# A transformer kernel's feed-forward stages: gate and shift rows summed and broadcast by GpSimd instead of TensorE

**Profile.** The page is one execution under the profiler, slowest core; times in us unless marked ns, Lnnn a source line. Parts: engine busy times, 40 slices in busy tenths (PEclk is TensorE's granted clock), DMA queues, the critical chain, the costliest instruction groups (busy, mean ns, idle before and its releaser), DMA issues.

```text
span 2724.3 us, 34156 instructions
## 1 busy us (share of the span) xinstructions
PE 2656.0 (97%) x13951; PEld 2219.1 (81%) x13951; DVE 1981.2 (73%) x2243; ACT 1299.1 (48%) x1451; POOL 0.8 (0%) x6
## 2 busy tenths in 40 slices
PE   6999999999999999999999999899999999998998
PEld 3888877888888877788888899778888889987887
DVE  4767887877768878877877767677787786856754
ACT  2444565544434566544544534554454454445443
POOL 0000000000000000000000000000000000000000
PEclk8999999999999999999999999999999999999999
DMA  7876864677687864677777758437768767763752
GB/s 278 290 287 218 301 211 166 228 261 253 243 290 249 295 225 157 209 260 260 239 261 243 259 197 287 160 126 275 263 212 284 248 242 245 241 205 112 239 201 92
DMA packets 324595, 634.21 MB, mean 233 GB/s; under 512 B 12370, under 2 KB 92434, under 8 KB 324440
## 3 DMA queue, kind: packets, MB, share of 16 engines
q1 hardware_dynamic: 311904, 620.78, 66.4%
q10 hardware_dynamic: 12536, 11.25, 1.5%
HBM read 630.88 MB, written 8.97 MB: 235 GB/s over the span
## 4 chain that ended last, share of the span: by engine, by line
PE 86%; DVE 9%; ACT 2%; issue 1%; DMA 1%; ACTq 0%; DVEq 0%; SPq 0%
PE bank L1465 19%; PE bank L1467 19%; PE bank L1466 19%; PE acc L1465 8%; PE acc L1467 8%; PE acc L1466 7%; DVE w_both L970 3%; PE bank L1574 1%; PE bank L1526 1%; DVE softmax L1179 1%; PE bank L1719 1%; DVE x L1033 1%; PE acc L1702 1%; DVE w_extra L970 1%; DVE work L1031 1%
## 5 line engine op out<-in xcount | busy, mean ns | idle before, releaser
L970 DVE TENSOR_TENSOR w_both<-raw,w_both 128x2048 fp32r<-128x2048 f32 x412 | 941.4, 2289 | 492.2 <-ACT w_both L549 491.3
L549 ACT ACTIVATE w_both<-raw 128x2048 fp32r<-128x2048 f32 x412 | 786.2, 1912 | 525.5 <-PE bank L1467 326.1
L1465 PE MATMUL bank<-w_both,h 128*128 128x512 f32 (+1 forms) x2016 | 773.7, 384 | 2.1 <-DVE w_both L970 1.8
L1467 PE MATMUL bank<-w_both,h 128*128 128x512 f32 (+1 forms) x2016 | 759.3, 377 | 0.0
L1466 PE MATMUL bank<-w_both,h 128*128 128x512 f32 (+1 forms) x2016 | 758.5, 376 | 0.0
L1465 PEld LDWEIGHTS bank<-w_both,h 128*128 128x128 f32 x2016 | 380.3, 189 | 75.1 <-issue 4.4
L1467 PEld LDWEIGHTS bank<-w_both,h 128*128 128x128 f32 x2016 | 379.9, 188 | 70.8
L1466 PEld LDWEIGHTS bank<-w_both,h 128*128 128x128 f32 x2016 | 380.5, 189 | 66.4 <-issue 1.0
L1004 DVE SCALAR_TENSOR_TENSOR ada_sum<-raw,c_act,ada_sum 128x512 f32<-128x512 f32 x476 | 357.5, 751 | 14.1
L1465 PE MATMUL acc<-w_both,y 128*128 128x512 f32 x896 | 356.4, 398 | 0.9 <-DVE softmax L1179 0.9
L1467 PE MATMUL acc<-w_both,y 128*128 128x512 f32 x896 | 349.5, 390 | 0.0
(11 more groups left out here) (196 smaller groups left out, 2355.3 us busy)
## 6 DMA issues: line engine op xcount, KB each, us to landing
raw<-in_w_ada_all SPq DMA_DIRECT2D x136, 1024.0 KB, 5.3
raw<-in_w_in SPq DMA_DIRECT2D x128, 1024.0 KB, 5.6
raw<-in_ffn_gate_all SPq DMA_DIRECT2D x88, 1024.0 KB, 5.2
raw<-in_ffn_up_all SPq DMA_DIRECT2D x88, 1024.0 KB, 5.4
raw<-in_ffn_down_all SPq DMA_DIRECT2D x88, 1024.0 KB, 5.0
raw<-in_w_branch SPq DMA_DIRECT2D x12, 1024.0 KB, 7.2
raw<-in_w_out SPq DMA_DIRECT2D x8, 1024.0 KB, 5.1
raw<-in_w_conv_out SPq DMA_DIRECT2D x8, 1024.0 KB, 4.9
```

Source lines behind the costliest of these rows:

```text
L549: activate(halves_of[n][0], src, ACT.Copy).then_inc(high_ready.sem, 1)
L970: tensor(halves_of[n][1], raw_of("unit", s, k, 0)[0], halves_of[n][0].bitcast(F32), ALU.subtract).then_inc(low_ready.sem, 1)
L1465: mm(dst, a_h, b_h, start=start, stop=False, skip_group_check=True)
L1467: return mm(dst, a_l, b_h, start=False, stop=True, skip_group_check=True)
```

**Timings so far.**

| what | value |
|---|---|
| median time of 3 runs | 2726.28 us (2724.70 to 2727.91) |
| time of the profiled execution | 2726.13 us, span 2724.3 us |
| granted TensorE clock, mean | 0.995 |
| TensorE matmul (PE) busy | 2656.0 us, 97% |
| VectorE (DVE) busy | 1981.2 us, 73% |
| ScalarE (ACT) busy | 1299.1 us, 48% |
| GpSimd (POOL) busy | 0.8 us, 6 instructions |
| chain that ended last, by engine | PE 86%, DVE 9%, ACT 2% |
| HBM traffic | 235 GB/s over the span |

**Reference program.**

```python
c_act = jax.nn.silu(c)
for l in range(DEPTH):
    mod = (c_act @ w_ada[l] + b_ada[l]).reshape(B, N_MOD, D_MODEL)
    h = modulate(rms_norm(x, norm_gain[l, 0]), mod[:, 0], mod[:, 1])
    x = x + 0.5 * mod[:, 2][:, None, :] * swiglu(h, ffn_w_gate[l, 0], ffn_w_up[l, 0], ffn_w_down[l, 0])
    h = modulate(rms_norm(x, norm_gain[l, 1]), mod[:, 3], mod[:, 4])
    x = x + mod[:, 5][:, None, :] * hybrid_mixer(h, ...)
    h = modulate(rms_norm(x, norm_gain[l, 2]), mod[:, 6], mod[:, 7])
    x = x + 0.5 * mod[:, 8][:, None, :] * swiglu(h, ffn_w_gate[l, 1], ffn_w_up[l, 1], ffn_w_down[l, 1])

def modulate(h, shift, scale):
    return h * (1 + scale[:, None, :]) + shift[:, None, :]
def swiglu(h, w_gate, w_up, w_down):
    return (jax.nn.silu(h @ w_gate) * (h @ w_up)) @ w_down
```

**Patch.** Feed-forward stages no longer handle their pairs 0 to 3 (gate, shift) on TensorE. GpSimd reduces `ada_sum` over the partitions into one row (`row_in_bias`), which is what then frees `ada_sum` (`ada_used`), and broadcasts the row into its half of `gate_all` or `shift_all`. The scale pairs 4 and 5 stay on TensorE, pair 4 split as before. Mixer stages are unchanged. The matmul units' wait for the copy out of `bank[1]` is dropped.

```diff
--- before.py
+++ after.py
@@ -100,13 +100,14 @@
              "a": ((4, 5), (7, 9), (11, 13), (15, 17), (20, 22), (24, 26)),
              "b": ((4, 5), (8, 10), (14, 16), (26, 28), (30, 32), (34, 36))}
 
-ADA_AT = {"f": {7: 0, 12: 1, 17: 2, 22: 3, 27: 4, 31: 5},
+
+ADA_AT = {"f": {27: 4, 31: 5},
           "a": {4: 0, 8: 1, 12: 2, 16: 3, 19: 4, 29: 5},
           "b": {5: 0, 9: 1, 15: 2, 28: 3, 32: 4, 36: 5}}
 
 
 
-SPLIT = {"f": (0, 1, 2, 3, 4), "a": (1, 2, 3), "b": (0, 1, 2, 3, 4, 5)}
+SPLIT = {"f": (4,), "a": (1, 2, 3), "b": (0, 1, 2, 3, 4, 5)}
 
 QKG, POOLS, CONVW, CVEC, PARAMS = 0, 8, 16, 64, 80
 ID, UPTO, ONES, CAUSAL, CONSTS = 0, 128, 256, 384, 640
@@ -161,6 +162,7 @@
         bias_at = -(-nc.sbuf_base // 32) * 32
         bias_t = sb("bias_t", [P, 2, 768])
         ada_in_bias = nc.alloc_sbuf_tensor_at("ada_in_bias", [P, 2, 512], F32R, offset=bias_at)
+        row_in_bias = nc.alloc_sbuf_tensor_at("row_in_bias", [P, 512], F32, offset=bias_at + 4 * 1024)
         ada_in_y = nc.alloc_sbuf_tensor_at("ada_in_y", [P, 2, 512], F32R, offset=y_at + 4 * 2 * S * 4)
         const = sb("const", [P, CONSTS])
         params = sb("params", [P, PARAMS])
@@ -296,8 +298,8 @@
         seed_landed = signal("seed_landed", 6 * 16, 6 * 16, 6 * 16)
         ada_part = signal("ada_part", 6 * 8, 6 * 8, 6 * 8)
         ada_used = signal("ada_used", 6, 6, 6)
-        ada_high_ready = signal("ada_high_ready", 5, 3, 6)
-        ada_split = signal("ada_split", 5, 3, 6)
+        ada_high_ready = signal("ada_high_ready", 1, 3, 6)
+        ada_split = signal("ada_split", 1, 3, 6)
         mod_ready = signal("mod_ready", 6, 6, 6, 4)
         gain_landed = signal("gain_landed", 16, 16, 16, 16)
 
@@ -946,6 +948,25 @@
         def _(pool):
             pool.memset(eps[:, :], EPS).then_inc(zeros_ready.sem, 1)
             pool.memset(seed[:, :], 0.0).then_inc(zeros_ready.sem, 1)
+            for s, kind in enumerate(STAGES):
+                if kind != "f":
+                    continue
+                for p in range(min(4, len(ada_pairs(s)))):
+                    pool.wait_ge(ada_part.sem, ada_part.at(s, 8 * p + 8))
+                    if p:
+                        pool.wait_ge(mod_ready.sem, mod_ready.at(s, p))
+                    pool.tensor_reduce(row_in_bias[0:1, :], ada_sum[:, :], mybir.AxisListType.C, ALU.add
+                                       ).then_inc(ada_used.sem, 1)
+                    pool.wait_ge(ada_used.sem, ada_used.at(s, p + 1))
+                    if p == 0 and s:
+                        pool.wait_ge(x_ready.sem, x_ready.at(s - 1, 4))
+                    elif p == 0:
+                        pool.wait_ge(first_done.sem, 4)
+                    elif p == 2:
+                        pool.wait_ge(normed.sem, normed.at(s, 4))
+                    dst = gate_all if p < 2 else shift_all
+                    pool.partition_broadcast(dst[:, 512 * (p % 2):512 * (p % 2) + 512], row_in_bias[0:1, :]
+                                             ).then_inc(mod_ready.sem, 1)
 
 
         @block.vector
@@ -1558,8 +1579,6 @@
                 def gate(n, tt, part):
                     if n and part == 0:
                         pe.wait_ge(silu_ready.sem, silu_ready.at(s, 2 * (n - 1) + tt + 1))
-                        if tt == 1:
-                            mod_wait(s, sum(k < GATE[n] for k in ADA_AT["f"]))
                     block_unit(s, GATE[n] + part, tt, bank[tt][:, 0:BLOCKS[n]], part, PARTS[n], n == 0)
 
                 def up(n, tt, part, first=0, end=None):
```

**After the run.** The kernel now needs 47.9% more time.

| | before | after |
|---|---|---|
| median | 2726.47 us (4 runs) | 4034.47 us (4 runs, 4027.3 to 4037.6) |
| ratio | | 1.479, 95% interval 1.477 to 1.482 |
| span of the profiled execution | 2724.3 us | 4035.6 us |
| PE busy | 2656.0 us (97%) | 2722.6 us (67%) |
| DVE busy | 1981.2 us (73%) | 3279.1 us (81%) |

A forecast was written before the change was run, and what follows sets the result against it. TensorE (97% busy) sets the feed-forward pace, with waits for GpSimd's 60 us reductions added: seven stages lose 1,127 us, the last 32, minus 14 for matmuls, +1,145 us. Forecast 3,870 us, range 3,600 to 4,150.

The forecast's parts named there:

- The reduction's length: GpSimd's reduction of ada_sum in feed-forward stages: between 0.525 and 67 us, taken as 60 us, near the top.
- upper bound: GpSimd's reduction with partitions taken one after another: 128 times the 0.525 us fill, 67 us.
- one link: Feed-forward stages: VectorE may begin pair p+1's sums in ada_sum only when GpSimd's reduction of pair p has ended.
- The last stage: Last feed-forward stage: only a first wait of 46 us, partly hidden, plus 5 us of sums and conversions: 32 us lost.
- The other seven stages: Each feed-forward stage but the last: 32 us at the first wait, then three of 43 us, 161 us lost.
- The saving: TensorE in feed-forward stages: 60 matmuls removed at 0.227 us each, about 14 us off the path.
- The subtractions and copies taken from VectorE and ScalarE: VectorE's 30 subtractions and ScalarE's 60 copies, removed, lie off TensorE's path and count nothing.
- The broadcasts hide: GpSimd's broadcasts of the reduced row in feed-forward stages add nothing to the time.

**Why the prediction was right in sum, and where a step missed.**

The forecast was 3,870 us, the measured time 4,034.5 us (from 2,726.5): the direction and the size were right, within the range of 3,600 to 4,150, with 1,145 us forecast as the loss and 1,308 measured. The main cause is the partition reduction on GpSimd: 30 of them at 56.8 us each (the median), in a place that had 13.5 us to spare (the prediction read 13.6). With the reductions replaced by a copy of one row and all else kept, the kernel took 2715.3 us, 10.5 us less than before, so the rest of the change adds no time in sum.

**The reduction's length: right in value, wrong in its reason.** The prediction had one GpSimd row, a fill of 128x512 in 0.525 us, and took 128 times that as an upper bound, as if the partitions were gone through one after another; it settled on 60 us. Measured were 56.8. But with 64 partitions instead of 128 it stayed at 56.7 us, and with 256 columns instead of 512 it fell to 28.5 us: the cost is 0.111 us a column, the same for 64 and 128 partitions. That a bound worked out from partitions taken in turn lay close to the measured value was luck. The Trainium skill (GPSIMD Engine Reference, "Cross-partition — where GPSIMD wins") has 247.7 us for 128x2048; a quarter is 61.9 us by estimate, and the trace has 56.8, 8% less.

**How the reduction reaches the path: half of it missed.** The prediction knew one link, that the next pair's sums must wait until `ada_sum` has been reduced. In the changed kernel that wait is only 197.5 us in all. What fills the time is that VectorE's conversion (raw minus high part, both in SBUF) takes 45.4 to 49.6 us instead of 2.3 when it starts inside a reduction. In the kernel before, with 16 reductions of a constant tile added (two in each feed-forward stage) and no sum waiting for them, the time rose by 645 us, 40 us for each: the hold alone is enough. With the changed kernel's conversions in these stages written by an instruction with one SBUF input, the hold disappeared and the kernel still took 3985.6 us, with 1,399.5 us of waiting for `ada_sum`: the link alone is enough too. The two overlap in time, which is why the sum by one of them came near. The Trainium skill (SBUF — State Buffer, "Who interferes with whom") states that a VectorE instruction with two SBUF inputs contends with a GpSimd instruction that reads SBUF, that the ports they share are an exclusive lock, and that the order of issue decides who blocks. This trace agrees: 48.8 us for the conversion with two SBUF inputs that started after the reduction, 0.64 us each for two instructions with one input in PSUM in the same reduction.

**The last stage, forecast at 32 us, lost 75.** It has two reductions, and the prediction counted the second as free, since no sum waits for it. From the end of pair 0's sums to the end the stage took 163.0 us before and 237.6 after. With the one-input conversions it took 201.6 us, 39 us lost, 7 more than the 32; the other 36 us go with the second reduction, which in the changed kernel holds up a conversion for 47.3 us and with the one-input conversions none. This is the step that a reader of the buffers alone can't get right.

**The other seven stages, forecast at 161 us each, lost 177.** The reduction was 3 us shorter than assumed, but within a stage one follows the other at 71.8 to 79.6 us, 75.1 on average, where the forecast had 60 + 11 = 71. What it left out is a pause on GpSimd: a reduction that follows a broadcast closely starts 3 to 8 us after its sums are done, while the first one of a stage, after a long pause, starts 0.1 us after them. The pauses go with the alternation of the two operations: each is preceded by two instructions named MODIFY_POOL_CONFIG, 120 in all, and 21 of the 30 broadcasts start 5.8 to 6.1 us after the reduction's end. With a copy in the reduction's place there are two such instructions, and a broadcast starts 0.1 us after the copy. The Trainium skill (GPSIMD Engine Reference, "Instruction dispatch") gives about 6 us of code loading without a visible instruction for the first call to a freshly loaded kernel, counted from MODIFY_POOL_CONFIG. The 5.8 to 6.1 us ahead of most broadcasts fit it in size; that they are code loading is not shown. Between a broadcast and the next reduction of the stage lie 8 to 12 us, part of it spent on waiting for the sums; what the rest consists of is open.

**The saving: right, 3 us too high.** Sixty matmuls at 0.227 us make 13.6 us; without the reductions the kernel was 10.5 us faster (ratio 0.9962, 0.9948 to 0.9976). The subtractions and copies taken from VectorE and ScalarE gave nothing beyond it, as forecast.

**The broadcasts hide: right.** They take 0.8 to 2.5 us in the changed kernel and up to 2.7 us in the one without reductions, which is faster than before all the same.

**Left out: TensorE's clock.** The granted clock averaged 0.841 (0.995 before), and 0.65 in the 58 us of one reduction, in which TensorE was busy 14.8 us. In the 18.35 us from that reduction's end to the next one's start the clock was 0.72, and TensorE was busy 12.25 us, so it had idle time at that clock too. The same 13,891 matmuls were busy 2722.6 us, against 2642.0 without the reductions. How much of these 81 us lies on the path was not separated from the rest.

**What to carry to other kernels.**

Before work moves to an idle engine, compare its length there with the gap that it must fit into, and ask what it shares with the busy engines while it runs: here 57 us stood against a gap of 13.5 us, and the reduction also held up VectorE's conversions, which had nothing to do with it. When a wait in the profile is far too small for the loss, compare the mean duration of unchanged instructions; a mean that went from 2.3 to 5.5 us is a wait of another kind. And removing one of two overlapping causes shows almost nothing (49 of 1,308 us here), so add a suspected cost alone to the old kernel as well.

**What the runs showed of the hardware.**

- GpSimd's float32 reduction over the partitions takes 56.8 us for 512 columns and 28.5 us for 256, and 56.7 us for 512 columns of 64 partitions.
- While it runs, VectorE's conversion with two SBUF inputs (raw minus high part, 128x2048) stands still, and is released about 6.7 us before the end that the profile shows for the reduction (48.6 us from 951.52 to 1000.10, with the reduction ending at 1006.81). The conversion with one SBUF input and an accumulator output (2.28 us) and instructions with one input in PSUM (0.64 us) are not held. No other VectorE instruction with two SBUF inputs came to run in those 50 us.
- It works the other way round as well, on a small scale. A broadcast took 0.80 us in all 30 cases where the conversions have one SBUF input; in the kernel without reductions, with the ordinary conversions of 2.3 us around it, most broadcasts into the gate took 2.7 us. One reduction that began at 1150.69, while a conversion ran until 1151.81, shows 57.77 us instead of 56.77; with the one-input conversions none took more than 56.78.
- A reduction and a broadcast in turn cost a pause each: most broadcasts start 5.8 to 6.1 us after the reduction's end, with two MODIFY_POOL_CONFIG instructions in between. Reductions alone start 0.1 us behind their sums, and a broadcast 0.1 us behind a copy.
